# Edges of the second attention: who makes the low parts of x, two copies before the last eviction, and waits for single banks

### What is the reference?

```python
proj = x @ w_in                     # (512 x 1024) @ (1024 x 6672)
q, k, v, z_att, z_ssm, xbc, dt = split(proj)
# attention 2: 16 heads of 64, causal, masked and biased scores
p = exp(q @ k.T + bias - lse)
o = p @ v
# state space branch
xbc = silu(causal_depthwise_conv(xbc, conv_w) + conv_b)
```

### Which lines change?

The low parts of x go from GpSimd to VectorE: the first three come ahead of the normalisation of the last heads, five behind it. ScalarE makes the first two high parts ahead of the last eviction, the other six behind it. TensorE enters attention 2 with a wait in each of its first two steps, for the evictions of the two banks that the step writes, where it had one wait for all four banks; VectorE waits only for evictions of earlier tiles. Behind attention 2, TensorE waits for the last raw output (`o_raw`) ahead of the first tile, and for its normalisation (`o_ready`) only ahead of the second.

```diff
 # TensorE, in scores(n)
+                    if n in (2 * NPU, 2 * NPU + 1):
+                        pe.wait_ge(ev[0], PE_OT2 // 2 + n % 2 - 1)
+                        pe.wait_ge(ev[1], PE_OT2 // 2 + n % 2 - 1)
 # TensorE, program
-            pe.wait_ge(ev[0], PE_OT2 // 2)
-            pe.wait_ge(ev[1], PE_OT2 // 2)
             attend((2, 3))
             pe.wait_ge(p_ready, 4 * NU)
-            pe.wait_ge(o_ready, 4 * PAIRS)
+            pe.wait_ge(o_raw, 4 * PAIRS)
             for i in range(12):
+                if i == 1:
+                    pe.wait_ge(o_ready, 4 * PAIRS)
 # ScalarE, end of attend, then program
                 evict_pt(last_n - 1)
+                if before_last:
+                    before_last()
                 evict_o(last_n // TT - 1)
-            attend((2, 3))
-            act.wait_ge(s_full, 4 * NU)
-            for k in range(KT):
-                A(RCr[:, k, :], RA[:, k, :], ACT.Copy).then_inc(x_hi, 1)
+            def x_hi_parts(ks):
+                for k in ks:
+                    A(RCr[:, k, :], RA[:, k, :], ACT.Copy).then_inc(x_hi, 1)
+            def first_x_hi():
+                act.wait_ge(s_full, 4 * NU)
+                x_hi_parts((0, 1))
+            attend((2, 3), first_x_hi)
+            x_hi_parts(range(2, KT))
 # VectorE, end of attend, then program
                 evict_pt(last_n - 1)
                 invert(last_n // TT - 1)
+                if before_last:
+                    before_last()
                 normalise(last_n // TT - 1)
-            dve.wait_ge(ev[0], PE_OT2 // 2)
-            dve.wait_ge(ev[1], PE_OT2 // 2)
+            dve.wait_ge(ev[0], (PE_Q2 + 16) // 2)
+            dve.wait_ge(ev[1], (PE_Q2 + 16) // 2)
             dve.sem_inc(rinv_used, 1)
-            attend((2, 3))
+            def x_rest(ks):
+                for k in ks:
+                    dve.wait_ge(x_hi, 16 + k + 1)
+                    v.tensor_tensor(RDr[:, k, :], RA[:, k, :], RCr[:, k, :].bitcast(F32), ALU.subtract).then_inc(x_lo, 1)
+            attend((2, 3), lambda: x_rest(range(3)))
+            x_rest(range(3, KT))
 # GpSimd
-            pool.wait_ge(s_full, 4 * NU)
-            remainders(RDr, RCr, RA, 16, range(KT))
```

More of the change, by code:

```diff
@@ L1323, in hi, with attend @@
                 A(part(m), tile, ACT.Copy).then_inc(w_hi, 1)
-            def attend(groups):
+            def attend(groups, before_last=None):
                 first, last_n = groups[0] * NPU, (groups[-1] + 1) * NPU
@@ L2473, in _ @@
                                          bass.IndirectOffsetOnAxis(tok_row[:, 4 * j + t:4 * j + t + 1], 0)).then_inc(g_in[t], 16)
[L2475 to L2479, removed]
             pool.wait_ge(x1_ok, 2 * KT)
```

### What did one profiled run look like?

How to read it: one execution, slowest core, us unless ns; L and a number is a source line. 1 busy time by engine, 2 the same in 40 slices (tenths; PEclk the granted TensorE clock), 3 DMA queues, 4 the chain that set the end, 5 groups by cost and what they waited for, 6 DMA issues and landing times.

```text
span 1319.3 us, 17760 instructions
## 1 busy us (share of the span) xinstructions
PE 1231.7 (93%) x6946; PEld 873.0 (66%) x6946; DVE 636.4 (48%) x1180; ACT 460.8 (35%) x833; POOL 169.6 (13%) x136
## 2 busy tenths in 40 slices
PE   4899999999999989999989799999998999999995
PEld 1676566678887755444445268897656788787783
DVE  1654366554445454311111266424654675958545
ACT  3324226642222241111111252123664366564314
POOL 1200010000000000000000200700503018622003
PEclk9899999999999999999999799999999999999998
DMA  9555342113332299999999923322001222112201
GB/s 355 208 205 176 112 155 92 59 34 98 98 98 91 103 407 408 412 411 412 411 411 405 411 81 96 96 74 87 1 1 39 90 81 64 49 52 92 88 24 64
DMA packets 61633, 219.37 MB, mean 166 GB/s; under 512 B 6368, under 2 KB 6760, under 8 KB 61552
## 3 DMA queue, kind: packets, MB, share of 16 engines
q1 hardware_dynamic: 55440, 198.86, 41.4%
q10 hardware_dynamic: 3664, 10.47, 2.1%
q0 software_dynamic: 2448, 8.91, 1.7%
HBM read 203.52 MB, written 14.70 MB: 165 GB/s over the span
## 4 chain that ended last, share of the span: by engine, by line
PE 79%; DMA 7%; DVE 4%; ACT 4%; issue 4%; POOL 1%; SPq 0%; ACTq 0%; DVEq 0%; POOLq 0%
PE ps L663 12%; PE ps L664 12%; PE ps L665 12%; PE ps L961 6%; PE ps L942 4%; DMA ring<-in_w_moe 4%; PE ps L982 3%; PE ps L759 3%; PE ps L782 3%; PE ps L769 3%; PE ps L704 2%; PE ps L706 2%; PE ps L705 2%; PE ps L730 1%; DMA RG<-expert_rows,small 1%
## 5 line engine op out<-in xcount | busy, mean ns | idle before, releaser
L1675 DVE TENSOR_TENSOR ring_r<-ring,ring_r 128x1024 fp32r<-128x1024 f32 x115 | 143.7, 1253 | 198.3 <-ACT ring_r L1323 197.6
L1323 ACT ACTIVATE ring_r<-ring 128x1024 fp32r<-128x1024 f32 x116 | 121.2, 1052 | 204.6 <-PE ps L665 166.8
L663 PE MATMUL ps<-RB_r,ring_r 128*128 128x512 f32 x320 | 126.9, 396 | 1.1 <-DVE RH L1721 1.1
L665 PE MATMUL ps<-RB_r,ring_r 128*128 128x512 f32 x320 | 124.6, 389 | 0.0
L663 PE MATMUL ps<-RC_r,ring_r 128*128 128x512 f32 x224 | 91.1, 407 | 4.6 <-POOL RD_r L2479 3.7
L665 PE MATMUL ps<-RC_r,ring_r 128*128 128x512 f32 x224 | 87.8, 392 | 0.0
L664 PE MATMUL ps<-RD_r,ring_r 128*128 128x512 f32 x224 | 87.7, 392 | 0.0
L664 PE MATMUL ps<-RG_r,ring_r 128*128 128x512 f32 x208 | 81.1, 390 | 0.0
L1968 DVE TENSOR_SCALAR RH<-ps,small 128x256 f32<-128x256 f32 x72 | 31.5, 480 | 87.2 <-PE ps L942 87.0
L961 PE MATMUL ps<-ring,RH 128*64 128x512 f32 x308 | 73.3, 595 | 0.0
L2472 POOL DMA_INDIRECT RC<-expert_rows,small x4 | 3.8, 958 | 535.4 <-POOLq L2467 534.5
(11 more groups left out here) (482 smaller groups left out, 2655.3 us busy)
## 6 DMA issues: line engine op xcount, KB each, us to landing
ring<-in_w_moe SPq DMA_DIRECT2D x108, 512.0 KB, 15.6
ring<-in_w_post SPq DMA_DIRECT2D x68, 512.0 KB, 3.6
ring<-in_w_pre SPq DMA_DIRECT2D x48, 512.0 KB, 3.6
RE<-in_w_moe SPq DMA_DIRECT2D x36, 512.0 KB, 16.2
RF<-in_w_moe SPq DMA_DIRECT2D x36, 512.0 KB, 15.6
ring<-in_w_pre SPq DMA_DIRECT2D x16, 1024.0 KB, 6.9
expert_rows<-RD ACTq DMA_DIRECT2D x15, 512.0 KB, 6.8
ring<-in_w_pre SPq DMA_DIRECT2D x3, 2048.0 KB, 16.9
```

The lines of the kernel that those rows point to most:

```text
L663: mm(out, part(m)[:, w], xh(k), start=first and k == 0, stop=False)
L665: ins = mm(out, remainder(m)[:, w], xh(k), start=False, stop=last and k == n_k - 1)
L1323: A(part(m), tile, ACT.Copy).then_inc(w_hi, 1)
L1675: v.tensor_tensor(remainder(m), arrival(m)[2], part(m).bitcast(F32), ALU.subtract).then_inc(w_split, 1)
```

### How fast was the old version?

| what | value |
|---|---|
| time, median of 3 runs | 1323.54 us (1323.48 to 1325.14) |
| span of the profiled execution, first to last instruction | 1319.3 us |
| TensorE busy | 1231.7 us (93%) |
| VectorE, ScalarE, GpSimd busy | 636.4, 460.8, 169.6 us |
| share of TensorE in the chain that ended last | 79% |
| last eviction ahead of attention 2, ScalarE | 911.29 to 912.13 us |

### Did it help?

Run time went down by 0.59%.

The time falls from 1323.91 us (1323.48 to 1325.14, 4 runs) to 1316.45 us (1313.41 to 1318.36, 4 runs): ratio 0.9941, 95% interval 0.9924 to 0.9958. That is 7.5 us less, with an interval of 5.6 to 10.1 us. The profiled execution of the changed kernel took 1318.36 us, of which the span is 1316.6 us.

The account below looks back on a forecast made before the run. The prediction took TensorE to set the pace, with waits at both edges of attention 2. Gains of 1.0 and 5.8 us sum to 6.8, so 1323.5 becomes 1316.7 us; it predicted 1317.0 us, range 1315.4 to 1319.6.

Parts of the forecast that it names:

- The entry: Ahead of attention 2's first scores: TensorE's 1.03 us wait for all four banks goes, gaining 1.0 us.
- everything behind the edges: After attention 2: all later work moves forward with TensorE, by the whole 6.8 us.
- a falling clock: Behind attention 2: some gain may be lost to a clock falling as in this stretch now; no size given.
- The exit: First tile behind attention 2: GpSimd no longer paces it, so it ends 5.8 us earlier.
- The end of the old tile: First tile behind attention 2, before the change: its 24 matmuls last until about 1009.2 us.
- TensorE's start: First tile behind attention 2: TensorE starts near 997.4 us, when the eviction is done, instead of 999.05.
- the two copies ahead of it: ScalarE, end of attention 2: two copies from 995.5 to 996.6 us use idle time, delaying the eviction by 0.2.
- VectorE's rate: Low parts behind attention 2: VectorE's subtraction takes 0.69 us against 1.28; the last part comes at about 1002.5 us.
- the predicted end of the tile: First tile behind attention 2: with the last step of 0.7 us it ends near 1003.4 instead of 1009.2 us.
- a fall at the exit: Rival: TensorE's clock stays at half for two tiles, 10.6 us more, giving 1327 us; chance of slower 0.03.
- VectorE's weight remainders: Behind attention 2: they now queue behind the low parts and may cost some of the gain; no size given.
- The sum: Both edges of attention 2: 1.0 + 5.8 = 6.8 us gained, so 1323.5 - 6.8 = 1316.7 us.

Follow-up runs that it names:

- the first comparison: The full change against the kernel before, four timed runs each: 1316.45 us against 1323.91 us, ratio 0.9941.

### Why was the prediction right, and which of its terms were off?

**Main cause.** The kernel became faster by about 7 us mainly because VectorE, and no longer GpSimd, makes the eight low parts of x that the first tile behind attention 2 takes one by one. With this one change on the kernel before, the stretch from the last product of attention to the second tile fell from 13.68 to 8.57 us, and the time from 1324.18 to 1317.83 us (ratio 0.9950, interval 0.9934 to 0.9967). With the rest of the change kept and the low parts given back to GpSimd, the stretch was 12.24 us and the time 1321.03. The full change, run beside these two, took 1317.85 us, no less than VectorE alone. With GpSimd kept, the rest of the change was worth 3.2 us in the times (1324.18 to 1321.03); on top of VectorE's low parts it shortens the edges further in the traces, but no time shows it. GpSimd makes a part every 1.24 us, and one takes 2.26; VectorE makes one every 0.61 us, faster than TensorE's step of 0.69. The Trainium skill says so of the two engines ("GPSIMD Engine Reference", 4.1 Engine selection): elementwise work with two inputs is about twice as slow on GpSimd; these traces agree, with 1282 ns against 683 ns for one part.

**What each part of the change is worth in the traces.** The exit is the stretch from the last product of attention with v to the second `xbc` tile, the entry that from the last matmul of v to VectorE's first bias instruction. VectorE alone gives 5.11 us at the exit. The order alone, with GpSimd making the low parts (two high parts ahead of the last eviction, a wait for the raw output ahead of the first tile), gives 1.44. Both together give 6.36, a little less than their sum of 6.55. The waits for single banks give 1.07 us at the entry (2.56 to 1.49 us). The middle of the attention, between the two, stays at 82.3 us in all traces, so nothing of the earlier start is given back there. 6.36 + 1.07 - 0.06 (the middle was 82.25 and is 82.31) = 7.37 us.

**The entry.** The prediction counted 1.0 us, since the first scores needn't wait for the last eviction; 1.07 measured. With the one wait for all four banks put back in the changed kernel the entry was 2.56 us again. The measured times can't show it: that kernel took 1315.97 us, less than the 1317.85 of the full change, within the spread of both.

**What lies behind the edges.** The prediction let everything behind the edges move forward with TensorE by the whole sum. It named a falling clock as a possible loss, but for the exit. The step did not hold in the traces: from the second tile to the end of the span both traces of the changed kernel took 311.2 us, where the kernel before took 309.9. In a stretch of 20 us some 200 us behind the second tile the granted clock was 0.91 instead of 1.00. The same fall stood in the trace with GpSimd put back, and in none of the three with the old waits at the entry. So some 1.3 to 1.4 of the 7.37 us were given back in the traced executions; the cause of that fall stays open, and what the entry is worth in time is not shown.

**The exit.** The prediction counted 5.8 us; 6.36 measured. The mechanism held, the term was sized too small in three places.
- The end of the old tile was put at about 1009.2 us; the next tile began at 1009.41 (0.2 us).
- TensorE's start was put 1.67 us behind the last product with v; it came 1.41 us behind it (0.26 us). Half of this is the eviction, which the two copies ahead of it were to delay by 0.2 us; they delayed it by 0.07 (it began 0.72 us behind the last product, and 0.65 before the change).
- VectorE's rate was taken from the duration of one instruction, 0.69 us. In a row they follow each other every 0.61 us, so the last low part came 6.15 us behind the last product and not 6.8, and TensorE, not VectorE, set the end of the tile.

The second and third point together are 0.35 us: the predicted end of the tile, 1003.4, lies 7.67 us behind the last product (995.73), and the second tile began 7.32 us behind it. Some 0.2 of the 0.35 us are the prediction's own addition: the last low part at 1002.5 and a last step of 0.7 make 1003.2, not 1003.4. With the 0.21 us of the first point this is the 0.56 us that was missing.

**The two things that might have taken it back.** The clock: the prediction named a fall at the exit as the way to a slower kernel. After the change the granted clock was 1.00 there. Before, it was 0.50 from 1001.2 to 1004.3 us, the lower of its two levels (1.2 GHz), in a tile in which TensorE waited for a low part at most of its steps. That fall cost little: with GpSimd back in the changed kernel the clock stayed at 1.00 through the same kind of tile, and GpSimd's eight parts took 10.94 us there against 10.92. VectorE's weight remainders, which now queue behind the low parts: the next one started at 1004.37 us, and the second tile began without a wait.

**The sum.** It gave 6.8 us, the edges gave 7.37, and the times 7.5 us (1316.45 against 1317.0 predicted). The agreement of 7.37 with 7.5 is partly luck: the interval of the times is 5.6 to 10.1 us, the full change run a second time gave 6.3 us by the medians, and the edges leave out the 1.35 us behind them. A single pair of spans would have misled by far more, with 2.7 us.

### What carries over to other kernels?

Where TensorE starts a tile from operands that another engine makes piece by piece, compare the interval between two pieces with TensorE's time for one step: it matters only while the maker is slower, and then it is paid once per piece. Give such a run to the fastest engine that is idle at that edge, and take its rate from instructions in a row, not from the duration of one. At an edge, judge a change of a few microseconds by the stretch between two fixed instructions of the trace: here it repeated to 0.02 us, while whole executions of one kernel spread over 2 to 5 us. Then look at the rest of the span too: here 1.35 us of a gain of 7.37 were lost 200 us later.

### What did the runs show of the hardware that was not expected?

VectorE and GpSimd held each other up. In the changed kernel with the low parts on GpSimd, VectorE's subtraction of a weight remainder, two inputs from SBUF, began at 1000.39 us, 0.05 behind the start of a GpSimd part (1000.34 to 1001.63), and took 2.32 us where the median of 115 such instructions is 1.225 us. GpSimd's next part, begun at 1001.57, took 2.26 us instead of 1.28. Its excess of 1.0 us is about the time that the VectorE instruction still had to run (1001.63 to 1002.71), as if the two had taken turns. In the kernel before it was the same: such a subtraction began at 1002.18 us and took 1.54, and GpSimd's part begun at 1002.58 took 2.27. The Trainium skill has this as a rule ("SBUF — State Buffer", Who interferes with whom): a VectorE instruction with two SBUF inputs contends with a GpSimd instruction that reads SBUF, their shared ports are an exclusive lock, and the order of issue decides which of the two blocks. These lengths agree. In the changed kernel, with GpSimd out of this stretch, the first such subtraction behind attention 2 took 1.23 us (from 1004.37).

The clock fell partly at the same, partly at different places in two executions of one program. In the two traces of the changed kernel the granted clock between 475 and 500 us was 0.81 and 0.93, between 600 and 700 us 1.00 and 0.98, and in the 20 us from about 1205 us 0.91 in both. In the four runs of the first comparison the spans of this kernel were 1311.7 to 1316.6 us: 1311.7 and 1313.4 at a mean granted clock of 0.987, 1316.6 at 0.981 and 1316.0 at 0.977.
